# Turning the stick-breaking weights and the memory probabilities: TensorE transposes, or VectorE blocks and a DRAM round trip

## The chip, the cores and the metric

The kernel runs on one core of a Trainium2 chip. Its engines are TensorE (PE: matmuls into PSUM), VectorE (DVE), ScalarE (ACT), GpSimd (POOL) and SyncE (SP, which here only issues DMAs). Each works through its own queue in order, and they meet through semaphores. The metric is the device time of one execution in microseconds.

## The reference, cut to what matters

A two-layer trunk over 512 tokens of width 2048, in float32. Both layers have a memory branch of 4 heads, and the second has stick-breaking attention of 12 heads:

```python
def memory_attention(q, mem_k, mem_v):            # 4 heads, 256 memory tokens
    s = jnp.einsum('bthd,bmhd->bhtm', qh, kh) * (MEM_HEAD_DIM ** -0.5)
    p = jax.nn.softmax(s, axis=-1)
    o = jnp.einsum('bhtm,bmhd->bthd', p, vh)
...
def one_block(args):                              # stick-breaking, 12 heads, blocks of 128 queries
    z = jnp.einsum('bhqd,bhkd->bhqk', q_blk, kh) * scale
    log_beta = jax.nn.log_sigmoid(z)
    log_keep = jnp.where(mask, jax.nn.log_sigmoid(-z), 0.0)
    later = lax.cumsum(log_keep, axis=3, reverse=True) - log_keep
    w = jnp.where(mask, jnp.exp(log_beta + later), 0.0)
    return jnp.einsum('bhqk,bhkd->bhqd', w, vh)
```

Both `p` and `w` are made with queries on the partitions (the softmax and the running product go along a row), and the product with the values wants them with keys on the partitions. So each must be turned.

## The kernel before, in words

Every float32 product is three matmuls on fp32r parts: a value is split into a high part (ACT copies it, rounding) and a low part (DVE subtracts). `three_passes` is hi·hi, lo·hi, hi·lo. TensorE's stream is made of **slabs**: a slab is 512 input channels by 512 output columns of a weight matrix, four quarters (t = 0 to 3, one PSUM bank of `main` each) of 12 matmuls. `slab` takes **hooks**, pieces of other work put in front of a quarter. The weights of a slab come by one 1 MB DMA on SP's queue (`load_slab`, L454) and are split by ACT (L697) and DVE (L1325) one slab ahead (`split_next`); SP's wait lets a load go when the slab two before it has been split. ACT's split waits for the slab whose buffer it takes (`slab_done`).

**Stick-breaking heads.** A loop of three turns, eight slabs each, takes heads h = 0 to 3 two slabs at a time; call them A and B of head h. Three quarters hang on the order:
- `stick_scores`: 12 matmuls into `aux`; for h = 0 in front of quarter 1 of its own A, for the others right behind the values of the head before.
- ACT makes two sigmoids for each of four score blocks (L1222, L1223), DVE the chain of masks, running product (L1974) and product (L1977). The result `beta` is 1280 columns wide, as blocks above the diagonal are left out.
- `stick_transposed` (L2473): 10 transposes of 128x128 by TensorE into `aux`, at the start of B (h = 0: in front of quarter 1 of B). ACT (L1214) and DVE (L1960) split them out of PSUM into `wt_hi` and `wt_lo`.
- `stick_values` (L2484): 12 matmuls, two quarters after the transposes.

In slot A of every head ACT and DVE first split the next slab and then do the head's chain. In slot B of h = 1, DVE scales four gate banks (`gate_out`, L1514), the last when the slab is done; in slot B of h = 3 it does this with four query banks (`branch_out`, L1510). In slot B of h = 2 it does the gate products (L1985, L1986).

**Memory branch** (`mem_branch`, once a layer). Slab j has `mem_scores` of head j in front (j = 0: before quarter 1), `mem_values` of head j-1 before quarter 2, and `mem_transposed` (L2270, 8 transposes) before quarter 3. ACT's order in slab j: split, probabilities out of head j-1 (L844), exponentials of head j (L837). DVE: split with the row maximum inside, low parts of head j-1 (L1531), normalisation of head j (L1525). Behind the four slabs `project` runs half slabs (24 matmuls each); the values of head 3 stand in half 0 before its second quarter.

SP's queue there (`load_out`): two reads of `y_scratch` of 1 MB and the slabs of the output projection, each behind its own wait. POOL's queue adds weight blocks in DRAM by accumulating DMAs (`move`, L621), through all of the stick-breaking loop and part of each memory branch.

Of the kernel before, what the change touches and what calls it, by code (L numbers as in the profile page):

```python
# [19 lines left out]
P = 128  # L20
# [42 lines left out]
WT_WIDTH = (512, 512, 256)  # L63
Z_ORDER = ((1, 3, 0), (0, 2, 384), (2, 2, 0), (3, 1, 0))
# [45 lines left out]
def trunk(nc, x, x_t, mem, mem_t, gain_cols, chan_cols, w_mem_kv, w_in_a, w_rec_gate, w_in_gate,  # L110
# [31 lines left out]

    kv_dram = nc.dram_tensor("kv_scratch", [NB, P, 4, T], F32, kind="Internal").ap()

    with ExitStack() as ctx:
# [64 lines left out]
        wt_lo = split_at("wt_lo", [P, 1280], 2, 1280)  # L210
        ot = work[:, XR + 2048 * 2 + 2560:XR + 2048 * 2 + 3584].rearrange("p (b t) -> p b t", b=2)
# [10 lines left out]
        pmt_lo = split_at("pmt_lo", [P, NMB, T], 2, 1024)  # L222
        mo = four(3)
# [174 lines left out]
        wt_done = sem("wt_done")  # L398
# [7 lines left out]
        pt_done = sem("pt_done")  # L406
# [24 lines left out]
        sums_made = [sem(f"sums_made{n}") for n in range(4)]  # L431
# [16 lines left out]
        def _(sp):  # L448
# [12 lines left out]

            def load_in(w, G0):
# [55 lines left out]

            def load_proj(s, u):
# [19 lines left out]
            def load_out(s, y):  # L539
# [11 lines left out]
                sp.wait_ge(sums_made[2 * s], 16 * 32)  # L551
                load_proj(s, 2)
                sp.wait_ge(a_lo, 20 * s + 4)
# [9 lines left out]
                sp.wait_ge(sums_made[2 * s + 1], 16 * 32)  # L563
# [39 lines left out]
        def _(pool):  # L603
# [14 lines left out]
            def move(n, dst, src, op):  # L618
                for r in range(4):
                    rows = slice(2 * P * r, 2 * P * r + 2 * P)  # L620
                    pool.dma_start(dst[rows], src[rows], accum_op=op).then_inc(sums_made[n], 16)  # L621
# [30 lines left out]
            for n in range(4):  # L652
# [14 lines left out]
                move(n, t1, b11, ALU.bypass)  # L667
                move(n, t3, b12, ALU.bypass)
                pool.wait_ge(sums_made[n], 16 * 8)
                move(n, t1, b12, ALU.add)  # L670
                move(n, t3, b22, ALU.add)
                pool.wait_ge(sums_made[n], 16 * 16)
                move(n, t2, t1, ALU.bypass)
                pool.wait_ge(sums_made[n], 16 * 20)
                move(n, t2, b22, ALU.add)
                pool.wait_ge(sums_made[n], 16 * 24)
                move(n, t4, t2, ALU.bypass)
                pool.wait_ge(sums_made[n], 16 * 28)
                move(n, t4, b21, ALU.add)
# [3 lines left out]
        def _(act):  # L683
# [157 lines left out]
            def mem_probs_out(L, n):  # L841
                act.wait_ge(pt_done, 4 * L + n + 1)
                for m in range(NMB):
                    nc.scalar.activation(pmt_hi[:, m, :], aux[:, 2 + m, :], ACT.Copy).then_inc(pt_hi, 1)  # L844
# [360 lines left out]
            with act.Fori(0, NPAIR) as i:  # L1205
                for q in range(2):
                    G = 2 * i + (G_B + 1 + q)
                    for j in range(4):
                        h, second = (4 * q + j) // 2, j % 2
                        n = 4 * i + h  # L1210
                        if second:
                            act.wait_ge(wt_done, n + 1)
                            for b, w in enumerate(WT_WIDTH):
                                nc.scalar.activation(wt_hi[:, 512 * b:512 * b + w], aux[:, 1 + b, 0:w], ACT.Copy  # L1214
                                                     ).then_inc(wt_high, 1)
                        split_next(G, j)
                        if not second:
# [94 lines left out]
        def _(dve):  # L1312
# [208 lines left out]
            def mem_norm_probs(L, n):  # L1521
# [4 lines left out]
                last.then_inc(p_ready, 1)  # L1526

            def mem_probs_out(L, n):
                for m in range(NMB):
                    dve.wait_ge(pt_hi, 2 * (4 * L + n) + m + 1)  # L1530
                    V.tensor_tensor(pmt_lo[:, m, :], aux[:, 2 + m, :], pmt_hi[:, m, :].bitcast(F32), ALU.subtract  # L1531
                                    ).then_inc(pt_lo, 1)
# [417 lines left out]
            with dve.Fori(0, NPAIR) as i:  # L1950
                ch.enter(i, PER_B)
                for q in range(2):
                    G = 2 * i + (G_B + 1 + q)
                    for j in range(4):
                        h, second, slot = (4 * q + j) // 2, j % 2, 4 * q + j
                        n = 4 * i + h
                        if second:
                            for b, w in enumerate(WT_WIDTH):
                                dve.wait_ge(wt_high, 3 * n + b + 1)
                                V.tensor_tensor(wt_lo[:, 512 * b:512 * b + w], aux[:, 1 + b, 0:w],  # L1960
                                                wt_hi[:, 512 * b:512 * b + w].bitcast(F32), ALU.subtract
                                                ).then_inc(wt_low, 1)
                        split_next(G, j)
                        if not second:
                            for m, (t, _, _) in enumerate(Z_ORDER):
# [11 lines left out]
                                V.tensor_tensor(b[:, 0:w - 1], b[:, 0:w - 1], k[:, 1:w], ALU.mult).then_inc(w_ready, 1)  # L1977
                        if slot == 3:
# [142 lines left out]
        def _(pe):  # L2121
# [142 lines left out]
            def mem_transposed(L, n):  # L2264
                pe.wait_ge(p_ready, 4 * L + n + 1)
                if n:
                    pe.wait_ge(mo_read, 4 * L + n)
                for m in range(NMB):
                    for t in range(NT):
                        last = TE.transpose(aux[:, 2 + m, P * t:P * t + P], pm[:, t, P * m:P * m + P], ident[:])  # L2270
                last.then_inc(pt_done, 1)

            def mem_values(L, n):
                pe.wait_ge(mkv_lo, 4 * L + n + 1)
                pe.wait_ge(pt_lo, 2 * (4 * L + n) + 2)
                for m in range(NMB):
# [273 lines left out]
```

## Time and profile before

| | |
|---|---|
| median of 3 runs | 1468.64 us (1468.19 to 1468.73) |
| profiled execution, first to last instruction | 1466.5 us |
| PE busy | 1458.0 us, 99% |
| DVE / ACT busy | 997.5 / 716.3 us, 68% / 49% |
| stick-breaking loop, about | 923 to 1245 us |
| memory branches, about | 418 to 472 and 1250 to 1305 us |

The execution that was profiled has no separate device time; its span stands 2.1 us under the median, for what lies around the instructions. A busy PE means that a matmul is somewhere in the array: the start to start distance of two 512-column matmuls is 0.227 us, while one alone is listed with 0.39 us.

### The profile page before, as it was taken

Reading aid. Unit: us, or ns where it says so; the run is one execution under the profiler, and the core shown is the slowest. Engines: PE = TensorE matmul, PEld = TensorE weight load, DVE = VectorE, ACT = ScalarE, POOL = GpSimd, SP = SyncE. Lnnn points to the kernel's source line nnn. Section 1 sums busy time; section 2 is a strip of 40 time slices with the busy share of each in tenths; the row PEclk is TensorE's granted clock in tenths of the full one; section 3 lists DMA queues with packets and bytes.
Section 4 is the critical chain, followed back from the end, with each engine's and each line's share of the span. In section 5 each row is a group of like instructions: output and inputs, shape, how many; then the busy total and the mean of one; then the engine's idle time right before and its main releaser. Section 6 shows DMA issues by size and latency. Waiting matters only on the chain.

```text
span 1466.5 us, 18207 instructions
## 1 busy us (share of the span) xinstructions
PE 1458.0 (99%) x6842; PEld 1221.7 (83%) x6842; DVE 997.5 (68%) x1317; ACT 716.3 (49%) x1066; POOL 122.8 (8%) x184
## 2 busy tenths in 40 slices
PE   9999999999999999999999999999999999999998
PEld 7888888888888888888888888888888888888886
DVE  6775568465576896856579676556566566578987
ACT  6764544444544645763325654433333433455465
POOL 0001111111110000000010001111111011000000
PEclk9999999999999999999999999999999999999999
DMA  9877788777886987477989876687888888858853
GB/s 344 290 287 225 159 215 228 174 235 158 212 251 165 323 323 260 155 262 282 358 326 372 291 224 219 244 218 196 230 241 244 202 239 208 226 188 329 315 200 144
DMA packets 154189, 357.97 MB, mean 244 GB/s; under 512 B 7824, under 2 KB 23440, under 8 KB 150032
## 3 DMA queue, kind: packets, MB, share of 16 engines
q1 hardware_dynamic: 103824, 205.98, 40.3%
q0 software_dynamic: 29376, 102.77, 28.3%
q10 hardware_dynamic: 20928, 48.41, 9.0%
q8 instruction: 38, 0.62, 0.2%
q14 instruction: 23, 0.19, 0.0%
HBM read 310.99 MB, written 113.25 MB: 289 GB/s over the span
## 4 chain that ended last, share of the span: by engine, by line
PE 99%; DMA 0%; SPq 0%; ACT 0%; issue 0%; DVE 0%; ACTq 0%
PE main L2128 25%; PE main L2127 25%; PE main L2126 25%; PE aux L2127 6%; PE aux L2126 6%; PE aux L2128 6%; PE aux L2484 2%; PE aux L2473 1%; DMA w_raw<-in_w_mem_kv 0%; PE aux L2270 0%; PE main L2178 0%; PE aux L2178 0%; PE main L2199 0%; PE main L2202 0%; PE main L2205 0%; PE aux L2220 0%
## 5 line engine op out<-in xcount | busy, mean ns | idle before, releaser
L2126 PE MATMUL main<-act_hi,w_hi 128*128 128x512 f32 x1216 | 475.3, 391 | 0.0
L2127 PE MATMUL main<-act_lo,w_hi 128*128 128x512 f32 x1216 | 473.6, 389 | 0.0
L2128 PE MATMUL main<-act_hi,w_lo 128*128 128x512 f32 x1216 | 473.6, 389 | 0.0
L2128 PEld LDWEIGHTS main<-act_hi,w_lo 128*128 128x128 f32 x1216 | 228.3, 188 | 47.4
L2127 PEld LDWEIGHTS main<-act_lo,w_hi 128*128 128x128 f32 x1216 | 228.4, 188 | 46.7
L2126 PEld LDWEIGHTS main<-act_hi,w_hi 128*128 128x128 f32 x1216 | 228.4, 188 | 46.4
L1334 DVE SCALAR_TENSOR_TENSOR w_lo<-w_raw,gains,w_hi 128x512 fp32r<-128x512 f32 x180 | 123.3, 746 | 120.5 <-ACT w_hi L704 120.5
L704 ACT ACTIVATE w_hi<-w_raw,gains 128x512 fp32r<-128x512 f32 x180 | 115.4, 712 | 140.6 <-PE main L2128 121.9
L1325 DVE TENSOR_TENSOR w_lo<-w_raw,w_hi 128x1024 fp32r<-128x1024 f32 x88 | 104.1, 1222 | 105.2 <-ACT w_hi L697 105.0
L697 ACT ACTIVATE w_hi<-w_raw 128x1024 fp32r<-128x1024 f32 x88 | 88.5, 1057 | 169.5 <-PE main L2128 132.7
L2126 PE MATMUL main<-w_hi,act_hi 128*128 128x512 f32 (+1 forms) x432 | 163.5, 378 | 0.0
L2127 PE MATMUL main<-w_lo,act_hi 128*128 128x512 f32 (+1 forms) x432 | 163.4, 378 | 0.0
L2128 PE MATMUL main<-w_hi,act_lo 128*128 128x512 f32 (+1 forms) x432 | 163.1, 377 | 0.0
L2126 PE MATMUL aux<-w_hi,act_hi 128*128 128x512 f32 (+1 forms) x348 | 129.4, 372 | 0.0
L2127 PE MATMUL aux<-w_lo,act_hi 128*128 128x512 f32 (+1 forms) x348 | 129.2, 371 | 0.0
L2128 PE MATMUL aux<-w_hi,act_lo 128*128 128x512 f32 (+1 forms) x348 | 128.9, 370 | 0.0
L2126 PEld LDWEIGHTS main<-w_hi,act_hi 128*128 128x128 f32 x432 | 81.3, 188 | 15.6
L2128 PEld LDWEIGHTS main<-w_hi,act_lo 128*128 128x128 f32 x432 | 81.2, 188 | 15.2
L2127 PEld LDWEIGHTS main<-w_lo,act_hi 128*128 128x128 f32 x432 | 81.3, 188 | 14.8
L755 ACT ACTIVATE w_hi<-work 128x1024 fp32r<-128x1024 f32 x56 | 56.3, 1053 | 64.2 <-issue 53.7
L755 ACT ACTIVATE w_hi<-w_raw 128x1024 fp32r<-128x1024 f32 x56 | 56.2, 1051 | 57.3 <-issue 57.3
L1372 DVE TENSOR_TENSOR w_lo<-w_raw,w_hi 128x1024 fp32r<-128x1024 f32 x56 | 66.2, 1220 | 25.7 <-ACT w_hi L755 25.6
(321 smaller groups left out, 1861.4 us busy)
## 6 DMA issues: line engine op xcount, KB each, us to landing
w_raw<-in_w_in_a SPq DMA_DIRECT2D x32, 1024.0 KB, 6.7
w_raw<-in_w_in_b SPq DMA_DIRECT2D x32, 1024.0 KB, 7.9
weight_sums<-in_w_out_a POOLq DMA_DIRECT2D x48, 512.0 KB, 7.0
weight_sums<-in_w_out_b POOLq DMA_DIRECT2D x48, 512.0 KB, 7.2
weight_sums<-weight_sums POOLq DMA_DIRECT2D x32, 512.0 KB, 6.4
w_raw<-weight_sums SPq DMA_DIRECT2D x16, 1024.0 KB, 6.6
work<-weight_sums SPq DMA_DIRECT2D x16, 1024.0 KB, 7.5
w_raw<-in_w_mem_kv SPq DMA_DIRECT2D x13, 1024.0 KB, 5.2
```

Of the source, the lines that this page charges most:

```text
L697: nc.scalar.activation(w_hi[:, j % 2, k:k + 2, :], raw[:, k:k + 2, :], ACT.Copy).then_inc(hi_ready, 2)
L704: nc.scalar.activation(w_hi[:, j % 2, k, :], raw[:, k, :], ACT.Copy, scale=s).then_inc(hi_ready, 1)
L755: nc.scalar.activation(w_hi[:, u % 2, k:k + 2, :], proj_raw[RAW[u]][:, k:k + 2, :], ACT.Copy).then_inc(hi_ready, 2)
L1325: V.tensor_tensor(w_lo[:, j % 2, k:k + 2, :], w_raw[:, j % 2, k:k + 2, :], w_hi[:, j % 2, k:k + 2, :].bitcast(F32), ALU.subtract).then_inc ...
L1334: V.scalar_tensor_tensor(lo, raw[:, k, :], gain[:, KS * j + k:KS * j + k + 1], hi, ALU.mult, ALU.subtract).then_inc(lo_ready, 1)
L1372: V.tensor_tensor(w_lo[:, u % 2, k:k + 2, :], proj_raw[RAW[u]][:, k:k + 2, :], w_hi[:, u % 2, k:k + 2, :].bitcast(F32), ALU.subtract).then ...
L2126: TE.matmul(o, a[0], b[0], start=first, stop=False)
L2127: TE.matmul(o, a[0], b[1], start=False, stop=False)
L2128: return TE.matmul(o, a[1], b[0], start=False, stop=final)
L2473: last = TE.transpose(o, beta[:, t, c:c + P], ident[:])
L2484: last = TE.matmul(aux[:, 0, P * k:T], v, w, start=(k, n) == order[0], stop=(k, n) == order[-1])
```

## The change

It takes all `TE.transpose` of `beta` and `pm` away. DVE turns the data in 32x32 blocks into a staging tile (`turned`, 128x1280, or `pm_turned`, 128x1024), SP stores that in DRAM, waits for the store, and loads it in four DMAs of 32 partitions each into `wt_lo` (or `pmt_lo`), which holds plain float32 until ACT and DVE split it in place. The new orders: in slot A of heads 1 to 3 ACT and DVE do the head's chain first and split the next slab after it; the hooks of the transposes are gone, those of the values stay, but the values of memory head 3 move to the start of half 1. The four semaphores of the weight sums become one, so that sum n waits for sum n-1 to end.

```diff
# SP
+            def turn_weights(n):
+                sp.wait_ge(wt_turned, 4 * n + 4)
+                sp.dma_start(turn_dram.rearrange("r i c m -> (r i) (c m)"), turned).then_inc(turn_stored, 16)
+                sp.wait_ge(turn_stored, 16 * (4 + n) + 16)
+                for c in range(4):
+                    sp.dma_start(wt_lo[32 * c:32 * c + 32, :].rearrange("p (r m) -> p r m", r=4).bitcast(F32),
+                                 turn_dram[:, :, c, :].rearrange("r i m -> i r m")).then_inc(turn_loaded, 16)
...
+                if G0 == G_B:
+                    for q in range(1, 2 * NPAIR + 2):
+                        for j in range(4):
+                            n, ahead = divmod(4 * q + j - 7, 2)
+                            if ahead == 0 and 0 <= n < NB:
+                                turn_weights(n)
+                            load_slab(G0 + q, j, w[:, in_column(q):in_column(q) + C])
+                    return
...
+            def turn_probs(L, n):
+                sp.wait_ge(pt_turned, 4 * L + n + 1)
+                sp.dma_start(prob_dram.rearrange("r i c m -> (r i) (c m)"), pm_turned).then_inc(turn_stored, 16)
+                sp.wait_ge(turn_stored, 16 * (PROB_TURN[L] + n) + 16)
+                if n:
+                    sp.wait_ge(mo_done, 4 * L + n)
+                for c in range(4):
+                    sp.dma_start(pmt_at[1][32 * c:32 * c + 32, :].rearrange("p (r m) -> p r m", r=4).bitcast(F32),
+                                 prob_dram[:, :, c, :].rearrange("r i m -> i r m")).then_inc(turn_loaded, 16)
...
                 load_quad(y, q_k1[0], 0, KQ, 0, k1_loaded[0])
+                turn_probs(s, 0)
                 load_proj(s, 0)
                 load_quad(y, q_k1[1], 0, KQ, HALF, k1_loaded[1])
+                turn_probs(s, 1)
                 load_proj(s, 1)
+                turn_probs(s, 2)
                 sp.wait_ge(y_stored, 64 * s + 48)
...
                 load_proj(s, 2)
+                turn_probs(s, 3)
# ACT, memory and stick-breaking
-                act.wait_ge(pt_done, 4 * L + n + 1)
+                act.wait_ge(turn_loaded, 64 * (PROB_TURN[L] + n) + 64)
...
-                            act.wait_ge(wt_done, n + 1)
+                            act.wait_ge(turn_loaded, 64 * (4 + n) + 64)
...
-                        split_next(G, j)
+                        if second or h == 0:
+                            split_next(G, j)
...
+                            if h:
+                                split_next(G, j)
# DVE: the same two moves of split_next, and
+                V.transpose(pm_turned.rearrange("p (c n j) -> p n c j", c=4, j=32),
+                            pm.rearrange("p t (m c i) -> p (t m) c i", m=NMB, i=32)).then_inc(pt_turned, 1)
...
+                            dve.wait_ge(w_ready, 4 * n + 4)
+                            for k in range(NT):
+                                V.transpose(*turn_blocks(k)).then_inc(wt_turned, 1)
# PE
-            def mem_transposed(L, n):
-                pe.wait_ge(p_ready, 4 * L + n + 1)
...
-                        last = TE.transpose(aux[:, 2 + m, P * t:P * t + P], pm[:, t, P * m:P * m + P], ident[:])
...
-                half(s, 0, m01, 0, 0, values)
-                half(s, 1, m01, 0, 1)
+                half(s, 0, m01, 0, 0, freed(0))
+                half(s, 1, m01, 0, 1, values)
...
-            def stick_transposed(i, h):
-                pe.wait_ge(w_ready, 4 * (4 * i + h) + 4)
...
-                        last = TE.transpose(o, beta[:, t, c:c + P], ident[:])
...
-                            hooks = {late: lambda: stick_transposed(i, h),
-                                     late + 2: lambda: (stick_values(i, h), stick_scores(i, h + 1) if h < 3 else None)}
+                            hooks = {late + 2: lambda: (stick_values(i, h), stick_scores(i, h + 1) if h < 3 else None)}
```

## Rows read from the trace of the kernel before

**Rows 1.** The page: busy time (part 1) and chain of waits (part 4).
```profile
PE 1458.0 (99%) x6842; PEld 1221.7 (83%) x6842; DVE 997.5 (68%) x1317; ACT 716.3 (49%) x1066; POOL 122.8 (8%) x184
...
PE 99%; DMA 0%; SPq 0%; ACT 0%; issue 0%; DVE 0%; ACTq 0%
```

**Rows 2.** Pieces of the chain by time: start, length, what (second turn, then memory).
```profile
1050.09 1.09 PE aux L2473 x10
1056.65 1.90 PE aux L2484 x12
1074.09 1.09 PE aux L2473 x10
1080.65 1.90 PE aux L2484 x12
1100.81 1.09 PE aux L2473 x10
1107.37 1.90 PE aux L2484 x12
...
1258.08 0.87 PE aux L2270 x8
...
1301.86 0.87 PE aux L2270 x8
```

**Rows 3.** Timeline of VectorE, loop: start, length, operation [idle before, releaser].
```profile
1041.27 0.29 DVE L1970 TENSOR_TENSOR work<-work,m_keep 128x128 f32<-128x128 f32 x1 [0.49 <-ACT work L1223]
...
1047.31 0.69 DVE L1977 TENSOR_TENSOR work<-work 128x511 f32<-128x511 f32 x1
...
1089.96 0.69 DVE L1514 TENSOR_TENSOR work<-main,rstd_bc 128x512 f32<-128x512 f32 x1 [2.03 <-PE main L2128]
...
1091.27 2.37 DVE L1325 TENSOR_TENSOR w_lo<-w_raw,w_hi 128x1024 fp32r<-128x1024 f32 x2 [0.61 <-ACT w_hi L697]
```

**Rows 4.** Timelines of ScalarE and VectorE, loop: the split out of PSUM.
```profile
1051.22 1.36 ACT L1214 ACTIVATE wt_hi<-aux 128x512 fp32r<-128x512 f32 x3 [7.89 <-PE aux L2473]
...
1051.85 1.62 DVE L1960 TENSOR_TENSOR wt_lo<-aux,wt_hi 128x512 fp32r<-128x512 f32 x3 [3.85 <-ACT wt_hi L1214]
```

**Rows 5.** DMA issues: landing tile, source, queue, count, KB each, median us to landing.
```profile
kv<-kv_scratch ACTq DMA_DIRECT2D x13, 1024.0 KB, 6.9
y_scratch<-work ACTq DMA_DIRECT2D x8, 1024.0 KB, 9.6
kv_scratch<-v_out POOLq DMA_DIRECT2D x16, 384.0 KB, 4.9
vm<-y_scratch SPq DMA_DIRECT2D x3, 512.0 KB, 3.5
```

**Rows 6.** Timeline of SyncE's queue, memory branch of layer 1; landing of its second DMA.
```profile
1255.24 0.37 SPq L454 DMA_DIRECT2D w_raw<-in_w_in_b  x1
1255.65 0.51 SPq L537 DMA_DIRECT2D f_raw<-y_scratch  x1
...
DMA to landing us min/median/max: 13.0/13.0/13.0
```

**Rows 7.** Timelines of VectorE and ScalarE, memory branch and the halves behind it.
```profile
1256.29 1.14 DVE L1525 TENSOR_SCALAR work<-work,rinv 128x256 f32<-128x256 f32 x4
...
1307.58 1.28 ACT L858 ACT_TABLE_LOAD   x1
...
1310.83 2.29 DVE L1589 TENSOR_TENSOR work<-work 128x2048 f32<-128x2048 f32 x1 [0.34 <-ACT work L858]
...
1316.09 2.35 DVE L1372 TENSOR_TENSOR w_lo<-w_raw,w_hi 128x1024 fp32r<-128x1024 f32 x2
```

**Rows 8.** The last matmul; windows behind it: length, busy by engine, PEclk, DMA share, GB/s.
```profile
1459.24 0.39 PE L2128 MATMUL main<-w_hi,act_lo 128*128 128x512 f32 x1
...
1462.00:1463.00 1.00, 0.00 (x0) 0.00 (x0) 0.63 (x1) 0.63 (x1) 0.00 (x0) 1.00 0.33 129
1464.00:1465.00 1.00, 0.00 (x0) 0.00 (x0) 0.00 (x0) 0.00 (x0) 0.00 (x0) 0.50 1.03 397
```

More of the change, by code:

```diff
@@ L63 @@
 WT_WIDTH = (512, 512, 256)
+TURN_AT = (0, 4, 7, 9)
+PROB_TURN = (0, 16)
 Z_ORDER = ((1, 3, 0), (0, 2, 384), (2, 2, 0), (3, 1, 0))
@@ L222, in trunk, with probs_back @@
         pmt_lo = split_at("pmt_lo", [P, NMB, T], 2, 1024)
+        pm_turned = work[:, 1024:2048]
+        pmt_at = [w[:].rearrange("p m t -> p (m t)") for w in (pmt_hi, pmt_lo)]
+        def probs_back(w, m):
+            return w.rearrange("p (r t m j) -> p m t r j", r=4, t=NT, m=NMB)[:, m]
         mo = four(3)
@@ L397, in trunk @@
         w_ready = sem("w_ready")
-        wt_done = sem("wt_done")
+        wt_turned = sem("wt_turned")
+        turn_stored = sem("turn_stored")
+        turn_loaded = sem("turn_loaded")
         wt_high = sem("wt_high")
@@ L430, in trunk @@
         q22_loaded = [sem(f"q22_loaded{n}") for n in range(2)]
-        sums_made = [sem(f"sums_made{n}") for n in range(4)]
+        sums_made = sem("sums_made")
         sum_ready = sem("sum_ready")
@@ L666, in _ @@
                         store_value(m)
[L667 to L679, printed above, removed]
+                if n:
+                    pool.wait_ge(sums_made, 16 * 32 * n)
+                move(t1, b11, ALU.bypass)
+                move(t3, b12, ALU.bypass)
+                pool.wait_ge(sums_made, 16 * (32 * n + 8))
+                move(t1, b12, ALU.add)
+                move(t3, b22, ALU.add)
+                pool.wait_ge(sums_made, 16 * (32 * n + 16))
+                move(t2, t1, ALU.bypass)
+                pool.wait_ge(sums_made, 16 * (32 * n + 20))
+                move(t2, b22, ALU.add)
+                pool.wait_ge(sums_made, 16 * (32 * n + 24))
+                move(t4, t2, ALU.bypass)
+                pool.wait_ge(sums_made, 16 * (32 * n + 28))
+                move(t4, b21, ALU.add)
         @blk.scalar
@@ L841, in mem_probs_out @@
             def mem_probs_out(L, n):
-                act.wait_ge(pt_done, 4 * L + n + 1)
+                act.wait_ge(turn_loaded, 64 * (PROB_TURN[L] + n) + 64)
                 for m in range(NMB):
-                    nc.scalar.activation(pmt_hi[:, m, :], aux[:, 2 + m, :], ACT.Copy).then_inc(pt_hi, 1)
+                    part = slice(T * m, T * m + T)
+                    nc.scalar.activation(pmt_at[0][:, part], pmt_at[1][:, part].bitcast(F32), ACT.Copy).then_inc(pt_hi, 1)
             def mem_head(L, n):
@@ L1530, in mem_probs_out @@
                     dve.wait_ge(pt_hi, 2 * (4 * L + n) + m + 1)
-                    V.tensor_tensor(pmt_lo[:, m, :], aux[:, 2 + m, :], pmt_hi[:, m, :].bitcast(F32), ALU.subtract
-                                    ).then_inc(pt_lo, 1)
+                    part = slice(T * m, T * m + T)
+                    V.tensor_tensor(pmt_at[1][:, part], pmt_at[1][:, part].bitcast(F32),
+                                    pmt_at[0][:, part].bitcast(F32), ALU.subtract).then_inc(pt_lo, 1)
             def mem_head(L, n):
@@ L1959, in _ @@
                                 dve.wait_ge(wt_high, 3 * n + b + 1)
[L1960 to L1963, printed above, removed]
+                                part = slice(512 * b, 512 * b + w)
+                                V.tensor_tensor(wt_lo[:, part], wt_lo[:, part].bitcast(F32),
+                                                wt_hi[:, part].bitcast(F32), ALU.subtract).then_inc(wt_low, 1)
+                        if second or h == 0:
+                            split_next(G, j)
                         if not second:
@@ L2268, in mem_transposed @@
                 for m in range(NMB):
-                    for t in range(NT):
-                        last = TE.transpose(aux[:, 2 + m, P * t:P * t + P], pm[:, t, P * m:P * m + P], ident[:])
[L2271 to L2276, printed above, removed]
                     last = three_passes(aux[:, 2, :], (mv_hi[:, n % 2, m, :], mv_lo[:, n % 2, m, :]),
-                                        (pmt_hi[:, m, :], pmt_lo[:, m, :]), m == 0, m == NMB - 1)
+                                        [probs_back(w, m) for w in pmt_at], m == 0, m == NMB - 1)
                 last.then_inc(mo_done, 1)
```

43 lines of the change are left out of this document (26 added, 17 removed).

## The prediction

> **What bounds the kernel now.** I read the page's busy shares first, then its chain of waits, then the chain in order of time, and last the timelines around the transposes. The page shows TensorE busy for 1458.0 of 1466.5 us, and the chain is 99% PE, with DMA, SP, ACT and DVE at 0% each [rows 1]. So no wait of TensorE is there to be removed, and a shorter TensorE stream shortens the kernel by just that, as long as what now runs beside it stays beside it. The reader should see in the timelines how much room that is: ACT waits 7.89 us for the transposes of one head, then ACT and DVE need a short time, and TensorE reaches the values without a gap [rows 2, 4].
>
> **What is removed.** Ten transposes of a stick-breaking head hold the chain for 1.09 us, eight of a memory head for 0.87 us [rows 2]. Twelve heads and eight heads: 12 x 1.09 + 8 x 0.87 = 20.1 us. Nothing lay beside them, so this is a gain in full: 1468.6 - 20.1 = 1448.5 us if everything new is hidden. (The span is 2.1 us under the median of the runs; I add differences to the median.)
>
> **What is added, and the time there is for it.** Call T the time from the end of DVE's block transposes to the landing of the four loads. Everything turns on T and on the room that each head gives it.
>
> TensorE's clockwork first. From transposes to values there are 6.56 us = 1.09 + two quarters, so a quarter is 2.73 us and a slab 10.94 [rows 2]. Values take 1.90. From the values of h = 0 to the next transposes: 1074.09 - 1056.65 = 17.44 = 1.90 + scores + quarter + slab, so scores are 1.87. Without transposes the distance between the values of h = 0 and 1 becomes 24.00 - 1.09 = 22.9, of 1 and 2 (and 2 and 3) 26.72 - 1.09 = 25.6.
>
> DVE's chain of masks and products runs from 1041.27 to 1048.00, 6.7 us [rows 3]. The block transposes are not in this trace. They touch 1280 columns of float32 from SBUF to SBUF. The final product of the chain touches 511 columns in 0.69 us [rows 3]; I take the same rate, 1.7 us for the four. Bounds: 1.4 (no start-up) to 3.5 us (half rate). The Trainium skill, page VectorE: DVE Perf Modes, section on the three transpose paths, lists a 128x128 block set at 311 ns in bf16; ten of these would be 3.1 us, which would add 1.4 us to each wait below. Behind the loads come the split's high and low parts: 1051.22 to 1053.47, 2.25 us [rows 4]; the source is now SBUF, I leave it.
>
> Room for T = (next values) - (end of chain) - 1.7 - 2.25, with V the start of the values before:
> - h = 0: the chain ends at 1048.00; the values, at 1056.65 before, come to 1055.56. Room 3.6 us. The chain is late here because two table loads and the split stand ahead of the sigmoids, and this order is not changed.
> - h = 1: ACT and DVE now do the chain first, so it starts right behind the first scores, about V + 3.3, ends V + 10.0, transposes V + 11.7. Room 22.9 - 11.7 - 2.25 = 8.9.
> - h = 2: DVE's last gate bank waits for the end of the slab: 1089.96 + 0.69 [rows 3], that is V(1080.65) + 10.0. Chain to V + 16.7, transposes V + 18.4. Room 25.6 - 18.4 - 2.25 = 5.0.
> - h = 3: split and gate products (2.3 + 3.5 us, queued behind the low parts) delay the chain to V + 6.8; transposes end V + 15.2. Room 8.2.
>
> The moved split is safe: for h = 2 DVE's first low half is done near V + 19.6, TensorE wants it at V + 20.1. That is the tightest place on this side, and it breaks if block transposes run at half rate.
>
> **T itself.** A store of 640 KB, a wait of SP for it, then four loads of 160 KB, issued 0.37 us apart [rows 6]. None is in the trace. Nearest rows: stores of 384 KB land in 4.9 us and of 1024 KB in 9.6, loads of 512 KB in 3.5 and of 1024 KB in 6.9 [rows 5]. Store: 5.5 (nearer the small one, whose DRAM side is in 512-byte pieces, while this one has rows of 5 KB). Loads: 4.4 by interpolation + 1.1 for the spread of the issues. T = 11. Lower bound 3.5 + 3.5 + 1.1 = 8.1; upper 14 (store 7.5, loads 6.5, with POOL's accumulating DMAs in between).
>
> SP's queue: the next `load_slab` stands behind T's waits. It leaves some 10 us later, but ACT wants those weights more than a slab after, and a slab load needs 7 to 8 us; cost 0, with 2 us to spare.
>
> Stall of TensorE per turn at T = 11: 7.4 + 2.1 + 6.0 + 2.8 = 18.3; three turns: 55 us. At 8.1: 4.5 + 0 + 3.1 + 0, 23 us. At 14: 91 us.
>
> **Memory branch.** The normalisation of head 0 ends at 1257.4 [rows 7], the block transposes (1024 columns) near 1258.7. But SP has put a slab load of 1 MB and a `y_scratch` read of 1 MB on the same queue at 1255.2 and 1255.7, and the second lands only 13.0 us later, 1268.7 [rows 6]. I take the store as served behind them: it lands at 1270.5, the loads at 1275, the split is done at 1277; TensorE comes to the values at 1267.5. Stall 9.5. Behind it ACT's queue is blocked: the exponentials of head 1 stand behind the high parts of head 0, so the four heads become one long loop (split parts, exponentials, normalisation, transposes, store, loads: 2 + 2 + 1.3 + 1.2 + 9), about 15 us against 13.7 us of TensorE: 0.8 us each for heads 1 and 2. For head 3 the store waits behind two more reads and a projection load: ready at about 1323 against half 1 at 1319, 4.2 us. Then half 2: ACT's table load and sigmoid (3.2 us), and DVE's two products of 2.29 us, stand behind the high parts, and DVE's first low half for half 2 now ends 0.4 us ahead of TensorE (1317.3 against 1317.7, from 1301.86 + 0.87 + 2.73 + 6.82 + 5.46) [rows 2, 7]. It moves with the loads, so about 4 us more is lost. Sum 9.5 + 1.6 + 4.2 + 4 = 19.4 a layer, 39 for two. Lower bound: no queueing, T = 8: 1.2 + 1.4 + 3.8 = 6.4, 13 in all; upper 27 a layer, 54.
>
> **Clock.** The last matmul ends at 1459.6; the granted clock is still 1.00 in 1462 to 1463 and 0.50 in 1464 to 1465 [rows 8], so 2.4 GHz falls to 1.2 when TensorE has stood still for 4 to 5 us. Ten of the stalls (h = 0 and h = 2 in three turns, the first and last in two layers) are about that long or longer. Each may then cost from 0 to 2.2 us; I take 1.3: 13 us. (The Trainium skill, page TensorE: Matmul & The Clock Gate, part on the clock gate, says that idleness brings the half clock back; the rows agree.)
>
> **Sum**: 1468.6 - 20.1 + 55 + 39 + 13 = 1555 us.
>
> **Rivals.**
> 1. A quick bounce: T = 8.1. For it: loads of 512 KB do land in 3.5 us. Against: those ran when the queues were nearly empty, and the loop's DMA engines are busy with weight sums. 1468.6 - 20.1 + 23 + 13 + 0 = 1484. By the Trainium skill, DMA: Bandwidth & Descriptors, anatomy of one DMA, a DMA takes about 2.0 us + bytes/436e3, 3.5 us for each leg; the measured 6.9 and 9.6 us for 1 MB stand above its 4.4.
> 2. A slow bounce: T = 14, both legs share the engines with POOL's sums and the `kv` loads. -20.1 + 91 + 54 + 22: 1615.
> 3. Faster than before: the bounce ends inside the rooms. T would have to be about 5, both legs under 2 us each beside the issues. Then 3 x 1.4 = 4 us in the loop, some 4 in the branches: 1457. It decides at 6 x T - 3 x (3.6 + 5.0) < 13, T under 6.5. No row of this size is that quick, 3.5 is the least; that is against it.
> 4. No change: gains and stalls cancel at T near 6.5.
>
> **Numbers.** Forecast 0.50 (1515 to 1590), quick bounce 0.26, slow bounce 0.15, faster 0.07, none 0.02. All but the last two are slower by far more than 0.2%, which is about what a measurement can tell from none. Range: from the quick to the slow bounce, 1484 to 1615.
>
> **What would show it.** TensorE rows at L2484's successor waiting on DVE's low parts, longest for h = 0, next h = 2; ACT waits named after a DMA into `wt_lo` and `pmt_lo`; SP waiting for its own store; the half clock behind the long stalls. If the store and the loads together take under 7 us, or if the slab loads become late, the sum is wrong at its root; if DVE's turns cost over 3 us, h = 2 stalls at the start of its B as well.

## The result and the profile after

The changed kernel takes 1589.64 us (median of 4 runs, 1585.01 to 1601.45) against 1468.58 us: a ratio of 1.083, 95% interval 1.079 to 1.087. It is 121 us slower. The forecast was 1555 us, the range 1484 to 1615.

The page of the kernel after, its span, busy times, clock slices and chain of waits; it answers to [rows 1]:

```profile
span 1586.2 us, 17942 instructions
...
PE 1470.3 (93%) x6658; PEld 1225.8 (77%) x6658; DVE 1027.2 (65%) x1373; ACT 720.2 (45%) x1066; POOL 122.6 (8%) x184
...
PEclk9999999999989999999999998889889889999999
...
PE 72%; DMA 12%; DVE 7%; ACT 3%; issue 3%; SPq 2%; DVEq 0%; ACTq 0%
```

TensorE has 184 instructions fewer and is busy 12.3 us longer. The chain, which was PE alone, now runs through DMA, DVE, ACT and SP. The difference of the two spans can be written in three terms. The transposes that left take away 20.1 us. PE's idle time is 1586.2 - 1470.3 = 115.9 us against 8.5, so 107.4 more. And PE's busy time, which should have fallen to 1458.0 - 20.1 = 1437.9, is 32.4 more than that. -20.1 + 107.4 + 32.4 = 119.7, the difference of the spans; since the third term is what is left over, the sum proves nothing by itself. That most of this term is work at a lower clock is shown further down by the rows behind the stalls.

The waits of the kernel after (who waits, for what: us in total, times, longest):

```profile
ACT wt_hi L1276 <- DMA wt_lo<-turn_scratch: 210.1, 12, 22.9
...
PE aux L2540 <- DVE wt_lo L2030: 82.6, 11, 13.1
...
PE aux L2201 <- DVE pmt_lo L1600: 16.3, 2, 11.7
...
PE main L2201 <- DVE w_lo L1437: 6.4, 2, 3.5
```

L2540 is `stick_values`, which was L2484 in [rows 2]: 82.6 us of waiting in the loop. The first `mem_values` of each layer waits 16.3 us in sum, and half 2 of each output projection 6.4 us.

One stall of a head h = 2 by timelines (start, length, operation, in brackets the idle time before it and its releaser); VectorE, SyncE, ScalarE and TensorE:

```profile
1029.30 1.69 DVE L2050 STREAM_TRANSPOSE work<-work 128x512 f32<-128x512 f32 x4
...
1031.02 0.34 SPq L491 DMA_DIRECT2D turn_scratch<-work  x1
1039.63 2.47 SPq L494 DMA_DIRECT2D wt_lo<-turn_scratch  x4
...
1048.38 1.46 ACT L1276 ACTIVATE wt_hi<-wt_lo 128x512 fp32r<-128x512 f32 x3 [22.50 <-DMA wt_lo<-turn_scratch]
...
1050.73 0.80 PE L2540 MATMUL aux<-wt_hi,kv 128*128 128x512 f32 x1 [12.52 <-DVE wt_lo L2030]
```

The block transposes take 1.69 us. The store is issued at 1031.02, SP sees it landed at 1039.6, the last load lands at 1048.4: T is 17.4 us here. TensorE stands still for 12.5 of them. In [rows 4] the same ACT instructions waited 7.89 us for TensorE; here it is 22.50 for a DMA. The DMA issues of the kernel after (count, KB each, median us from issue to landing) give the same two legs:

```profile
turn_scratch<-work SPq DMA_DIRECT2D x12, 640.0 KB, 4.7
wt_lo<-turn_scratch SPq DMA_DIRECT2D x48, 160.0 KB, 6.0
...
prob_scratch<-work SPq DMA_DIRECT2D x8, 512.0 KB, 3.5
pmt_lo<-prob_scratch SPq DMA_DIRECT2D x32, 128.0 KB, 2.8
```

The twelve stalls and the twelve T (the last stall is none), from these timelines, by head and turn (us):

```
             h = 0                 h = 1                 h = 2                 h = 3
T            13.3  10.8  16.5      17.0  15.7  18.2      17.4   9.2  11.8      11.5  15.5   8.3
stall        9.86  8.00 13.05      7.89  6.43  8.81     12.52  4.35  6.94      0.51  4.21  0.0
mean T - stall (room)     3.2                   9.3                   4.9                   11.2 (first two)
room forecast             3.6                   8.9                   5.0                    8.2
```

The mean T is 13.8 us. Whether a stall brought the half clock shows in the values behind it. The groups of three high-part matmuls of `stick_values`, with the first matmul ahead of each, for the smallest stall and the next one, and ahead of them the block transposes of the head h = 3 that has the smallest stall:

```profile
1064.11 1.69 DVE L2050 STREAM_TRANSPOSE work<-work 128x512 f32<-128x512 f32 x4
...
1079.70 0.50 PE L2540 MATMUL aux<-wt_hi,kv 128*128 128x512 f32 x1 [0.51 <-DVE wt_lo L2030]
...
1080.27 0.68 PE L2540 MATMUL aux<-wt_hi,kv 128*128 128x512 f32 x3
...
1212.93 0.51 PE L2540 MATMUL aux<-wt_hi,kv 128*128 128x512 f32 x1 [4.21 <-DVE wt_lo L2030]
1213.60 1.16 PE L2540 MATMUL aux<-wt_hi,kv 128*128 128x512 f32 x3
```

Three matmuls take 0.68 us after a stall of 0.51 us and 1.16 after one of 4.21; after each of the ten stalls of 4.2 us or more they take 1.16 or 1.17. The clock, as windows of the kernel after (window, length, then busy time and instructions of PE, PEld, DVE, ACT, POOL, then granted clock, DMA share, GB/s): a long stall and what follows it, and then three longer stretches. The last of them is the time that the loop took before; here the loop lies some 18 us later and ends near 1355, and its granted clock is 0.89 in the mean.

```profile
966.00:976.00 10.00, 0.83 (x4) 0.37 (x2) 0.99 (x2) 1.65 (x4) 1.11 (x2) 0.75 1.01 328
976.00:984.00 8.00, 7.31 (x30) 6.67 (x31) 5.71 (x12) 4.15 (x10) 0.93 (x1) 0.67 0.75 251
```
```profile
418.00:480.00 62.00, 48.52 (x225) 40.04 (x225) 36.04 (x63) 25.51 (x60) 5.71 (x8) 0.89 0.86 244
480.00:923.00 443.00, 439.47 (x2114) 369.21 (x2114) 323.07 (x337) 229.98 (x282) 24.25 (x38) 1.00 0.79 280
923.00:1245.00 322.00, 266.35 (x1157) 222.50 (x1155) 164.77 (x287) 92.93 (x154) 41.45 (x58) 0.90 0.81 223
```

TensorE stands still from 966.8 to 976.7, and in the 8 us behind that the granted clock is 0.67 in the mean, a mix of the two levels, 1.2 and 2.4 GHz, while it is busy: 0.50 in each microsecond from 976 to 981, 1.00 from 982 on. The values that open this stretch take 3.89 us instead of the 1.90 of [rows 2]. They do so behind nine of the ten stalls, and 3.53 behind the one of 4.21, so the values alone lose 9 x 1.99 + 1.63 = 19.5 us to the half clock. From 480 to 923, where only one memory head is still turned, the clock is 1.00.

### The profile page after: what moved, and what is told of

It is laid out like the page before. It is cut to its first block, busy times and chain, and to the rows that moved or that the text cites. A ratio compares the mean times of both kernels' runs of the same rounds, so it can differ in the third digit from the quotient of the medians.

```text
span 1586.2 us, 17942 instructions
## 1 busy us (share of the span) xinstructions
PE 1470.3 (93%) x6658; PEld 1225.8 (77%) x6658; DVE 1027.2 (65%) x1373; ACT 720.2 (45%) x1066; POOL 122.6 (8%) x184
## 4 chain that ended last, share of the span: by engine, by line
PE 72%; DMA 12%; DVE 7%; ACT 3%; issue 3%; SPq 2%; DVEq 0%; ACTq 0%
PE main L2201 18%; PE main L2202 18%; PE main L2203 17%; PE aux L2201 6%; PE aux L2202 6%; PE aux L2203 5%; DMA wt_lo<-turn_scratch 5%; DMA turn_scratch<-work 4%; PE aux L2540 2%; DVE work L2044 2%; DMA prob_scratch<-work 2%; DMA pmt_lo<-prob_scratch 1%; SPq L494 1%; DVE work L2050 1%; DVE work L2040 1%
## 5 line engine op out<-in xcount | busy, mean ns | idle before, releaser
L2201 PEld LDWEIGHTS main<-act_hi,w_hi 128*128 128x128 f32 x1216 | 228.9, 188 | 47.6
L1390 DVE TENSOR_TENSOR w_lo<-w_raw,w_hi 128x1024 fp32r<-128x1024 f32 x88 | 103.8, 1218 | 63.8 <-ACT w_hi L757 63.7
L757 ACT ACTIVATE w_hi<-w_raw 128x1024 fp32r<-128x1024 f32 x88 | 88.1, 1048 | 101.0 <-PE main L2203 65.0
L2030 DVE TENSOR_TENSOR wt_lo<-wt_lo,wt_hi 128x512 fp32r<-128x512 f32 (+1 forms) x36 | 19.6, 599 | 153.2 <-ACT wt_hi L1276 153.2
L2540 PE MATMUL aux<-wt_hi,kv 128*128 128x128 f32 (+2 forms) x96 | 36.8, 482 | 82.6 <-DVE wt_lo L2030 82.6
L1276 ACT ACTIVATE wt_hi<-wt_lo 128x512 fp32r<-128x512 f32 (+1 forms) x36 | 17.5, 548 | 210.1 <-DMA wt_lo<-turn_scratch 210.1
L2540 PEld LDWEIGHTS aux<-wt_hi,kv 128*128 128x128 f32 x96 | 27.4, 301 | 90.3 <-DVE wt_lo L2030 87.2
```

What stands on the lines that cost most here:

```text
L757: nc.scalar.activation(w_hi[:, j % 2, k:k + 2, :], raw[:, k:k + 2, :], ACT.Copy).then_inc(hi_ready, 2)
L1276: nc.scalar.activation(wt_hi[:, part], wt_lo[:, part].bitcast(F32), ACT.Copy).then_inc(wt_high, 1)
L1390: V.tensor_tensor(w_lo[:, j % 2, k:k + 2, :], w_raw[:, j % 2, k:k + 2, :], w_hi[:, j % 2, k:k + 2, :].bitcast(F32), ALU.subtract).then_inc ...
L2030: V.tensor_tensor(wt_lo[:, part], wt_lo[:, part].bitcast(F32), wt_hi[:, part].bitcast(F32), ALU.subtract).then_inc(wt_low, 1)
L2201: TE.matmul(o, a[0], b[0], start=first, stop=False)
L2540: last = TE.matmul(aux[:, 0, P * k:T], v, w, start=(k, n) == order[0], stop=(k, n) == order[-1])
```

## The experiments

The theory that these rows suggest: the loss is T beyond each head's room, T is long because both legs share the DMA engines with POOL's weight sums, and the half clock behind the stalls adds to it. Rivals: the new orders of ACT and DVE or the block transposes cost by themselves; the two parts disturb one another; SP's queue order makes the memory heads late.

**One part alone.** `e1_stick_only` is the changed loop with the memory branch of before; `e2_mem_only` the reverse.

```diff
 # e1_stick_only: memory as before
-                half(s, 0, m01, 0, 0, freed(0))
-                half(s, 1, m01, 0, 1, values)
+                half(s, 0, m01, 0, 0, values)
+                half(s, 1, m01, 0, 1)
...
-                    hooks = {(1 if j == 0 else 0): lambda: mem_scores(L, j)}
+                    hooks = {(1 if j == 0 else 0): lambda: mem_scores(L, j), 3: lambda: mem_transposed(L, j)}
 # e2_mem_only: loop as before
-                        if second or h == 0:
-                            split_next(G, j)
+                        split_next(G, j)
...
+                            hooks = {late: lambda: stick_transposed(i, h),
```

> The stick-breaking part of the change alone; the memory probabilities are turned by TensorE as before. Theory A (each head has a fixed room between the end of its block transposes and its values; the round trip through DRAM of some 14 us overruns it, and the clock falls in the gaps): the loop alone costs about +94 us as the trace after shows, so about 1562 us. Rival B (the two parts disturb each other through SP's queue, which carries both): clearly under 1540 or over 1580, so that the two parts alone don't add up.

> The memory part of the change alone; the stick-breaking weights are turned by TensorE as before. Theory A: +18.6 us in layer 0 and about +7.5 in layer 1, so about 1495 us. Rival B: with the loop as before it fits in, under 1475 us.

Measured: `e1_stick_only` 1563.16 us, ratio 1.065 (1.058 to 1.073); `e2_mem_only` 1510.54 us, 1.028 (1.026 to 1.030). The first came out as expected, the second 15 us above its 1495. That is 94.6 and 42.0 us, 136 in sum where both together cost 121, so the parts don't aggravate one another; together they are cheaper by some 15 us, but the interval of the first alone is 11 us to either side, so that this size is uncertain. Waits of `e2_mem_only` for the memory heads:

```profile
PE aux L2174 <- DVE pmt_lo L1579: 26.1, 2, 14.3
```

Here the first memory head stalls for long in both layers (14.3 and 11.8, 26.1 us), in the kernel after only in the first (11.73 of 16.3, the second 4.58). The memory branch of layer 1 begins some 100 us later in the kernel after, since the loop is longer, and by then POOL's sums have run out: in its window 1354 to 1390 POOL executes nothing. In `e2_mem_only` they are still running. The same store lands in 7.2 us in the one and 11.2 in the other (1279.91 to 1291.1). This is where the saving lies in part; how it divides further was not tried.

**No bounce.** In `e3_no_bounce` the block transposes, the splits and all orders are as after, but ACT and DVE split `turned` in place of the loaded tile. The store and the loads are left out, so the 32x32 blocks stay in their groups of 32 partitions and the products are made of weights that are turned only within blocks.

```diff
-                                turn_weights(n)          # and turn_probs, all four of a layer
-                            act.wait_ge(turn_loaded, 64 * (4 + n) + 64)
+                            act.wait_ge(wt_turned, 4 * n + 4)
-                                nc.scalar.activation(wt_hi[:, part], wt_lo[:, part].bitcast(F32), ACT.Copy
+                                nc.scalar.activation(wt_hi[:, part], turned[:, part], ACT.Copy
```

> After, but the store to DRAM and the four loads are left out: ACT and DVE split the block-transposed tile itself, so the 32x32 blocks stay in their quadrants and the products are made of weights that are only turned within blocks. All of DVE's work, all orders and all other transfers stay. Theory A: the room is never overrun, 1468.6 - 20.1 = 1448.5 us, up to 1455 if the moved split or the gate work touches the path. Rival C (DVE's transposes or the later split hold TensorE up, not the round trip): above 1468, up to 1560.

Measured: 1456.7 us, 0.991 (0.990 to 0.993), 2 us above the range expected. Its waits of TensorE in these stages, and where two of the three lie:

```profile
PE aux L2176 <- DVE w_lo L1412: 3.2, 1, 3.2
PE main L2176 <- DVE w_lo L1412: 2.8, 2, 1.4
...
1300.83 0.47 PE L2176 MATMUL main<-w_hi,act_hi 128*128 128x512 f32 x1 [1.42 <-DVE w_lo L1412]
1326.03 0.47 PE L2176 MATMUL aux<-w_hi,act_hi 128*128 128x512 f32 x1 [3.15 <-DVE w_lo L1412]
```

No wait on `wt_lo` or `pmt_lo` is left. The 133 us between this kernel and the one after come with the store, the wait for it and the loads, the half clock behind the stalls included. The new orders cost nothing in the loop. Two waits of 1.4 us are left at half 2 of the output projections, where DVE's low parts are late. The third, 3.2 us, lies 25 us behind half 2 of layer 1, and the chain of waits leads from it to a load of `in_w_out_b` that took 10.1 us. These 6.0 us and a busy time of 1440.4, which is 2.5 over 1437.9, are why this kernel gains 12 us and not 20; that is the most that this version of the change could give if moving blocks cost nothing.

**Without POOL's sums in the loop.** `e4_no_sums` keeps the whole bounce and leaves out the weight sums of the second output projection, whose products take unsummed blocks in their place.

```diff
+                if n > 1:
+                    continue                              # POOL: sums 2 and 3
-                sp.wait_ge(sums_made, 16 * 32 * (2 * s + 1))
+                sp.wait_ge(sums_made, 16 * 32 * (s + 1))
+                if s: t1, t2, t3, t4 = b11, b21, b22, b11
```

> After, but POOL's weight sums of the second output projection are left out (its products take unsummed blocks in their place); in the loop no accumulating DMAs run then. Theory A1 (the round trip is long because it shares the DMA engines with the sums): T falls from some 14 to 8 or 9 us, the loop's stalls from 83 to about 30 us, and most clock falls go: about 1510 us. Rival D (a fixed latency of store, issue and load): T stays near 14 and the time stays within 10 us of 1590.

Measured: 1522.67 us, 1.037 (1.036 to 1.039), 67 us less than after, though 13 more than expected. DMA issues and waits of `e4_no_sums`, one head h = 3 by the timelines, and the values behind two stalls, the first at half clock, the second at full:

```profile
turn_scratch<-work SPq DMA_DIRECT2D x12, 640.0 KB, 2.9
wt_lo<-turn_scratch SPq DMA_DIRECT2D x48, 160.0 KB, 3.1
...
PE aux L2544 <- DVE wt_lo L2034: 23.8, 7, 5.6
PE aux L2205 <- DVE pmt_lo L1604: 18.0, 2, 13.7
...
1042.44 0.34 SPq L491 DMA_DIRECT2D turn_scratch<-work  x1
1045.34 1.75 SPq L494 DMA_DIRECT2D wt_lo<-turn_scratch  x4
...
1050.35 1.46 ACT L1280 ACTIVATE wt_hi<-wt_lo 128x512 fp32r<-128x512 f32 x3 [9.69 <-DMA wt_lo<-turn_scratch]
...
1141.43 0.80 PE L2544 MATMUL aux<-wt_hi,kv 128*128 128x512 f32 x1 [2.77 <-DVE wt_lo L2034]
1142.45 1.16 PE L2544 MATMUL aux<-wt_hi,kv 128*128 128x512 f32 x3
...
1258.24 0.50 PE L2544 MATMUL aux<-wt_hi,kv 128*128 128x512 f32 x1 [3.15 <-DVE wt_lo L2034]
1258.82 0.69 PE L2544 MATMUL aux<-wt_hi,kv 128*128 128x512 f32 x3
```

Each leg falls by 2 to 3 us, T to 7.5 to 9.4 (mean 8.2), and the loop's stalls from 82.6 to 23.8 us. That is the rival of a quick bounce, made real: at T = 8.1 the prediction had 23 us of stalls. The rooms can be read here as well: h = 0 stalls for 4.2 us at T = 7.6 (by the room of 3.6 it should be 4.0), h = 2 for 3.7 at 8.5 (3.5), h = 1 for 0.2 and h = 3 not at all. The first memory layer keeps its sums and its stall of 13.7 us. The clock still costs something here: the half clock stands behind five of the six longer stalls, a stall of 2.77 us among them, while behind one of 3.15 there is none, and PE is busy for 1458.2 us where 1437.9 was to be expected.

**Is it the half clock?** `e6_warm` gives TensorE 24 idle matmuls before the values of h = 0 and 2, so that it works through part of the wait.

```diff
+                pe.wait_ge(w_ready, 4 * (4 * i + h) + 4)
+                for _ in range(24 if h in (0, 2) else 0):
+                    TE.matmul(aux[:, 0, :], ident_r[:], act_hi[:, 0, :], start=True, stop=True)
```

> After, with 24 idle matmuls of 512 columns (5.4 us at 2.4 GHz) put in front of the values of heads 0 and 2, where TensorE waits 4 to 13 us. Theory E (TensorE's clock falls to 1.2 GHz in a stall of some 4 us, and the matmuls behind it pay about 3 us each time): the filled stalls no longer let it fall, the time goes down by 10 to 20 us, to 1570 to 1580. Rival F (the half clock costs nothing that the stall would not cost anyhow, and the idle matmuls only come on top where the stall is short): 1588 to 1600.

Measured: 1583.14 us (1579.74 to 1592.21), 1.079 (1.076 to 1.083), between the two ranges expected, and its interval overlaps that of the kernel after. The added matmuls are busy for 32.7 us, and the loop's stalls fall from 82.6 to 47.6, about the same amount. Without them PE is busy 1499.2 - 32.7 = 1466.5 us against 1470.3. One filled stall of a head h = 2:

```profile
1051.92 0.80 PE L2543 MATMUL aux<-wt_hi,kv 128*128 128x512 f32 x1 [7.01 <-DVE wt_lo L2030]
1052.94 1.16 PE L2543 MATMUL aux<-wt_hi,kv 128*128 128x512 f32 x3
```

The rows show why so little came back. The idle matmuls run at the start of the wait, and behind them TensorE still waits for 2.2 to 8.0 us at all six filled stalls. The values then take 3.89 us as before at three of them and 2.9 to 3.7 at the others. So the half clock was mostly not taken away, and this run doesn't tell what a stall filled to its end would save. That the clock costs what it does rests on the rows at half clock.

**Is it SP's order?** `e7_turn_ahead` puts the first memory turn before the 1 MB read of `y_scratch`.

```diff
-                load_quad(y, q_k1[0], 0, KQ, 0, k1_loaded[0])
                 turn_probs(s, 0)
+                load_quad(y, q_k1[0], 0, KQ, 0, k1_loaded[0])
```

> After, with one change in SP's queue: the turn of memory head 0 stands ahead of the 1 MB read of y_scratch. Theory G (the store of head 0 is slow, 12.8 us, since it is served behind 2 MB of reads issued just before it): its store falls to about 5 us, the 11.7 us stall of layer 0 to some 4, 8 to 16 us less in all, about 1576. Rival D (the store is slow because of POOL's sums): under 3 us of difference.

Measured: 1585.97 us, 1.079 (1.077 to 1.080). Pieces of the chain by time in layer 0, first of the kernel after, then of `e7_turn_ahead`:

```profile
426.66 1.26 DVE work L1593
427.93 12.83 DMA prob_scratch<-work
...
442.11 3.83 DMA pmt_lo<-prob_scratch
...
448.06 0.77 PE L2201 MATMUL aux<-pmt_hi,mv_hi 128*128 128x512 f32 x1 [11.73 <-DVE pmt_lo L1600]
```
```profile
428.07 9.63 DMA prob_scratch<-work
...
439.04 4.71 DMA pmt_lo<-prob_scratch
```

The store falls by 3.2 us and the stall from 11.73 to 9.47, by one trace of each. The store expected was 5 us and the time 1576; the times themselves differ by 3.7 us, within their intervals. In layer 1, where no sums run, the same move takes the store from 7.19 us (issued at 1370.95 in the kernel after) to 2.91. A slab load of 1 MB was issued some 3 us ahead of the store in both layers of `e7_turn_ahead`. So the read ahead explains 3 to 4 us of a store. With the order of the queue the same, the layer with sums is slower than the one without by 5.6 us in the kernel after (12.8 against 7.2) and by 6.7 here (9.6 against 2.9). In `e2_mem_only`, where the sums still run in layer 1, the store there takes 11.2 us against 7.2, 4.0 more. So the sums come to 4 to 7 us and are the larger part; no run takes those of layer 0 away to show it there.

**A turn without DRAM.** If moving blocks between groups of 32 partitions is cheap on the engines themselves, the room suffices. `e5_exchange` replaces store and loads by 16 copies of 32x320 (memory heads 0 to 2: 32x256), 10 on ACT and 6 on DVE; `e9_exchange6` is the same with 6 and 10, and in the memory branch DVE makes the low parts of the next head's keys before its copies; `e8_loop_exchange` has 6 and 10 in the loop only, and TensorE's transposes in the memory branch.

```diff
+        def exchange(op, dst, src, width, pairs):
+            for r, c in pairs:
+                op(dst[32 * c:32 * c + 32, width * r:width * r + width],
+                   src[32 * r:32 * r + 32, width * c:width * c + width]).then_inc(shifted, 1)
+                            exchange(act_copy, gath, turned, 320, PAIRS[0:N_ACT])        # ACT
+                            exchange(V.tensor_copy, gath, turned, 320, PAIRS[N_ACT:])    # DVE
```

> The change without its round trip, and with the right result: DVE turns the 32x32 blocks as in after, then the blocks change quadrants by sixteen copies of 32 partitions whose input and output start in different quadrants, ten on ACT and six on DVE, into a free tile; ACT and DVE split that. No DMA. Memory head 3 of each layer stays with TensorE. Theory A (only the time between block transposes and split matters, and the room is 3.6 to 8.9 us): the exchange takes about 3.5 us and fits, so 18 of the 20.1 us are gained, 1451 to 1458 us. Rival C (DVE and ACT have no time for it): stalls at the slab starts, 1465 to 1490.

> Only the stick-breaking weights are turned by DVE blocks and the exchange between quadrants; the memory probabilities stay with TensorE altogether. Six of the sixteen copies on ACT and ten on DVE, since a copy took 0.49 us on ACT and 0.35 on DVE. Theory A: the exchange takes 3.5 us instead of 4.9, the stalls of 1.5 us at h = 0 nearly go, and 10 to 13 us are gained: 1456 to 1459 us. Rival C (the remaining loss sits in the busier queues, not in the length of the exchange): 1462 to 1466, as the version before.

> The exchange for both parts (memory heads 0 to 2), six copies on ACT and ten on DVE, and in the memory branch the low parts of the next head's keys go ahead of DVE's copies. Theory A: as the loop alone, and up to 5 us less if the memory stalls of 1.0 us go: 1452 to 1459. Rival C: the memory branch gives back what it gains, within 1 us of the loop alone.

Measured: `e5_exchange` 1464.01 us, 0.997 (0.996 to 0.998); `e8_loop_exchange` 1460.20 us (1460.08 to 1461.22), 0.9945 (0.993 to 0.996), which is 8.3 us faster than the kernel before; `e9_exchange6` 1468.37 us, 1.000 (0.999 to 1.001). All three are slower than their theory had it (up to 1458, 1459 and 1459 us), `e8_loop_exchange` by 1 us only. The copies of `e5_exchange` in the timeline, then the waits of `e5_exchange`, then the loop's waits of `e8_loop_exchange`, and then those of `e9_exchange6` with a row of its VectorE:

```profile
1047.73 4.91 ACT L445 ACTIVATE work<-work 32x320 f32<-32x320 f32 x10 [6.44 <-DVE work L2056]
1047.73 2.08 DVE L230 COPY work<-work 32x320 f32<-32x320 f32 x6
```
```profile
PE aux L2560 <- DVE wt_lo L2036: 4.6, 3, 1.5
PE aux L2209 <- issue: 2.1, 2, 1.1
PE aux L2209 <- DVE pmt_lo L1606: 1.9, 2, 1.0
PE aux L2209 <- DVE mk_lo L1612: 1.4, 2, 1.0
```
```profile
PE aux L2532 <- DVE wt_lo L2012: 3.0, 4, 0.9
```
```profile
PE aux L2560 <- DVE wt_lo L2036: 10.6, 6, 4.7
...
1039.86 2.36 DVE L1388 TENSOR_TENSOR w_lo<-w_raw,w_hi 128x1024 fp32r<-128x1024 f32 x2 [6.70 <-issue]
```

A copy is 0.49 us on ACT and 0.35 on DVE, so the whole move is done 4.9 us after the block transposes with 10 and 6, in place of 13.8. With 6 and 10, in `e8_loop_exchange`, 4 waits under a microsecond are left in the loop. `e8_loop_exchange` should gain 12 x 1.09 = 13.1 us; 3.0 go to these waits, and PE's busy time is 1446.9 us, 2.0 over 1458.0 - 13.1. That is 8.1. In the memory branch the exchange takes off 6 x 0.87 = 5.2 us, and with 10 copies on ACT its waits of 2.1, 1.9 and 1.4 us give back 5.4: nothing is won. With 6 on ACT (`e9_exchange6`) the waits of the memory branch are 1.6 us in sum, but the same loop as that of `e8_loop_exchange` now has waits of 10.6 us in place of 3.0, one of them 4.7 us with values of 3.89 us behind it, and the kernel ends 8.2 us later. The two longest of these waits, 4.7 and 2.05 us, stand at h = 0 of the second and third turn, and ahead of each VectorE stands idle for 6.70 and 4.02 us at the start of the turn, waiting for nothing that the profile shows. The traces of the other kernels have no such gap on VectorE. What it is, and what it has to do with the memory branch, isn't settled; my expectation that the branch itself would give the gain back is not what these rows show.

## Why the prediction was right, and where it was not

The direction and the mechanism came out as forecast: TensorE ends up waiting for DVE's low parts, those for ACT, and ACT for the loads. Step by step:

- **Removed, 20.1 us**: near enough. `e3_no_bounce` and `e8_loop_exchange`, which hardly stall, are busy 2.5 and 2.0 us longer than the sum without their transposes.
- **Block transposes, 1.7 us**: 1.69 us, and 1.25 for memory. The 311 ns for a 128x128 set in bf16 in the Trainium skill (VectorE: DVE Perf Modes, the three transpose paths), taken ten times, would have been 3.1. Here an instruction of one such set in float32 takes 0.27 us and one of four sets 0.71, so that ten sets in four instructions come to 1.69; the price of a single one must not be multiplied.
- **The rooms 3.6, 8.9, 5.0, 8.2**: measured 3.2, 9.3, 4.9 and 11.2. Right within 0.4 us for three heads; that of h = 3 was put 3 us too low. The end of the block transposes was right, V + 15.2 by the forecast (V is the start of the values before) and 1065.80 - 1050.73 = 15.1 in the first turn. But TensorE, at half clock behind the stall of h = 2, takes 28.5 us from these values to the next ones and not 25.6, which the forecast had not carried into the room. Where nothing stalls, in `e3_no_bounce`, the room is 11.5 (from 1006.88 to the values at 1020.76, less 2.3 for the split) for another reason: VectorE is through with the gate products before the next scores, and the block transposes end at V + 11.7.
- **T = 11**: wrong, mean 13.8. This is the first term that failed, and it is the size that was off, not the place. I took the rows of quiet DMAs (512 KB in 3.5 us) and added little for POOL. `e4_no_sums` shows the price: without the sums the legs are 2.9 and 3.1 us and T is 8.2, with them 4.7 and 6.0 in the median and as bad as 8.9 and 9.3. The stalls of the loop are 82.6 us instead of 55, so 28 us lie here. At T = 13.8 the prediction's own formula gives 3 x (10.2 + 4.9 + 8.8 + 5.6) = 88. The estimate from the Trainium skill (DMA: Bandwidth & Descriptors, anatomy of one DMA), 3.5 us for a leg, is a fit to DMAs that GpSimd issues. It lies near the legs without the sums, 2.9 and 3.1, and well under those beside them.
- **Clock, 13 us**: wrong, some 30 (32.4, less the 2.5 that `e3_no_bounce` has at a clock of 1.00 nearly throughout). I counted ten falls at 1.3 us. In the loop the stretch from the first memory head of layer 0 to that of layer 1 grew as follows: last values at 1240.98 before and 1353.14 after, 112.2, less the 18.2 of layer 0, so 94.0 = 82.6 - 13.1 + 24.5. The rows show the half clock behind ten of these stalls, so each lost some 2.4 us, 1.99 of them in the values themselves; that is more than the upper end of the prediction's bound (0 to 2.2) and nearly twice the value taken in it. The count failed as well: I had six falls in the loop, h = 0 and 2 alone, and three of h = 1 and one of h = 3 came to them. Nor does the length of 4 to 5 us hold that the prediction read from one fall: in `e4_no_sums` a stall of 2.77 us brought the half clock and one of 3.15 did not. So the quick bounce, which had the clock at 0, was priced too low as well: with T at 8.2 that run's PE is busy for 20 us more than 1437.9, memory branches included. The prediction drew on the Trainium skill (TensorE: Matmul & The Clock Gate, Part 1) for idleness bringing the half clock back; the 3.89 us for values behind the stall agree.
- **Memory, 39 us less the transposes**: right in sum for layer 0, wrong for layer 1. The gap grows by 18.2 us in layer 0 (the forecast had 19.4 - 3.5 + 2.6 for two falls = 18.5; its four terms add up to 19.3), by 7.5 in layer 1. The agreement in layer 0 is in part luck: head 0 stalls for 11.73 us and not 9.5, heads 1 and 2 for 1.75 together where 1.6 was put, head 3 not at all where 4.2 was put, and the half clock takes more. The reason given for head 0, a store served behind a 1 MB read on the same queue, explains 3 to 4 us by `e7_turn_ahead`; the sums come to 4 to 7 more by the comparisons there. I had seen the sums in the rows of the loop and did not carry to the branch that they end earlier in layer 1 of the changed kernel, just because its loop is longer. Half 2 was put at 4 us and cost 3.5 and 2.9.
- **SP's slab loads**: their delay cost nothing: no wait of TensorE in the loop names a slab's parts.

By stage: the loop was forecast at 55 - 13.1 + 8 = 50 and came to 94, layer 1's branch at 18.5 and came to 7.5. These two misses, +44 and -11, make 33 of the 34 us between 1555 and 1589. That the time falls well inside the range owes something to their opposite signs. The outcome lies between the forecast and the rival of a slow bounce, whose T of 14 was nearly met in the loop, while its memory price of 27 us a layer was not.

## What to carry to other kernels

A round trip through DRAM costs what the other queues leave of the DMA engines, so price it from rows taken while they are busy, and then compare it with the room behind the engine chain, head by head: three of the four rooms were good to half a microsecond where the trip's length was off by a quarter. When an engine that sets the time stands still, price the clock as a term of its own, at every stall. And where a turn must leave TensorE, 32-partition copies on the engines beside it were better here than DRAM: they gained in the loop, and nothing in the memory branch.

## What the runs showed of the hardware

- Copies of 32x320 float32 from one group of 32 partitions to another took 0.49 us on ACT and 0.35 us on DVE, and all sixteen together were done in 4.9 us where the DRAM trip took 13.8 in the mean.
- The same 640 KB store and 160 KB loads landed in 2.9 and 3.1 us without POOL's accumulating DMAs, in 4.7 and 6.0 with them, on different queues. The 512 KB store of the first memory head took 12.8 us in the branch with the sums and 7.2 in the one without; with no 1 MB read right ahead of it, 9.6 and 2.9.
- The block transposes of 1280 columns of float32 took 1.69 us, 0.71 for 512 of them, where a product of 511 columns takes 0.69 [rows 3].
- The half clock outlasted the stall: behind 9.9 us of standing still the granted clock was 0.50 for some 4.5 us of work, and each stall of 4.2 us or more in the loop cost some 2.4 us beyond itself. A stall of 2.77 us brought it too, while one of 3.15 did not. What a stall filled to its end would save stays open after `e6_warm`.
